# Sums of squares for nine RMS norms: four broadcast matmuls on pair sums instead of eight on single squares

**Trace summary.** One profiled execution on the slowest core, in us unless ns is written; L12 is line 12 of the kernel. 1 busy time (PEld: TensorE's weight loads), 2 busy tenths in 40 slices (PEclk: granted clock), 3 DMA queues, 4 the chain that ended last, 5 costly groups with the idle time before them and its releaser, 6 DMA issues.

```text
span 1006.6 us, 16952 instructions; the slowest of 8 cores (997.7 to 1006.6 us)
## 1 busy us (share of the span) xinstructions
PE 949.8 (94%) x5624; PEld 471.8 (47%) x5624; DVE 402.9 (40%) x663; ACT 389.0 (39%) x729; POOL 243.7 (24%) x332
## 2 busy tenths in 40 slices
PE   4798799999988989999999999999999999999998
PEld 2344355555557764444444444444444444444443
DVE  5355365555645654656765211122321221121111
ACT  4456566777668971265772111112000111111000
POOL 2367255555440015233541300000000000010000
PEclk9899999999999999999999999999999999999999
DMA  9799343333168899100611454550487245548381
GB/s 198 151 260 246 98 97 75 74 75 82 50 152 156 218 278 241 27 1 1 100 24 20 64 83 79 84 84 10 86 144 129 43 83 84 84 67 133 72 148 63
DMA packets 68212, 104.81 MB, mean 104 GB/s; under 512 B 28320, under 2 KB 39328, under 8 KB 65952
## 3 DMA queue, kind: packets, MB, share of 16 engines
q0 software_dynamic: 28672, 50.99, 34.5%
q1 hardware_dynamic: 38160, 44.22, 14.7%
q10 hardware_dynamic: 1296, 8.52, 2.4%
HBM read 142.13 MB, written 12.58 MB: 154 GB/s over the span
## 4 chain that ended last, share of the span: by engine, by line
PE 84%; DMA 4%; SPq 3%; issue 3%; ACT 3%; DVE 3%; ACTq 0%; POOL 0%; DVEq 0%; POOLq 0%
PE psall L412 16%; PE psall L754 15%; PE psall L731 15%; PE psall L721 15%; PE psall L562 5%; PE psall L626 3%; PE psall L573 2%; PE psall L528 2%; PE psall L510 2%; PE psall L532 2%; SPq L1572 2%; DMA arena<-w_in_t 2%; PE psall L590 1%; PE psall L434 1%; DMA arena<-xt 1%
## 5 line engine op out<-in xcount | busy, mean ns | idle before, releaser
L412 PE MATMUL psall<-arena 128*128 128x512 bf16 x1032 | 239.1, 385 | 9.2 <-DVE arena L1100 8.2
L731 PE MATMUL psall<-arena 128*128 128x512 bf16 x704 | 166.3, 379 | 1.9 <-DVE arena L1291 1.9
L721 PE MATMUL psall<-arena 128*128 128x512 bf16 x704 | 166.3, 379 | 0.0
L1353 DVE TENSOR_TENSOR arena<-arena,psall 128x512 bf16<-128x512 f32 x88 | 60.5, 687 | 242.8 <-PE psall L731 239.8
L412 PEld LDWEIGHTS psall<-arena 128*128 128x128 bf16 x1032 | 98.8, 99 | 120.3 <-issue 16.7
L754 PE MATMUL psall<-arena 128*128 128x512 bf16 x704 | 152.4, 379 | 2.4 <-DVE arena L1353 2.2
L1056 ACT ACTIVATE arena<-psall 128x512 f32<-128x512 f32 x88 | 52.5, 597 | 254.1 <-PE psall L721 254.1
L754 PEld LDWEIGHTS psall<-arena 128*128 128x128 bf16 x704 | 68.7, 98 | 86.2 <-issue 3.8
L731 PEld LDWEIGHTS psall<-arena 128*128 128x128 bf16 x704 | 68.8, 98 | 85.2 <-issue 2.3
L721 PEld LDWEIGHTS psall<-arena 128*128 128x128 bf16 x704 | 68.9, 98 | 83.1
L1472 POOL TENSOR_TENSOR arena<-arena 128x512 bf16<-128x512 f32 (+1 forms) x72 | 71.7, 1014 | 129.6 <-PE psall L590 58.5
(11 more groups left out here) (119 smaller groups left out, 944.3 us busy)
## 6 DMA issues: line engine op xcount, KB each, us to landing
arena<-w_gu_t POOLq DMA_DIRECT2D x22, 1024.0 KB, 9.9
arena<-w_d_t POOLq DMA_DIRECT2D x8, 1408.0 KB, 17.4
arena<-w_in_t ACTq DMA_DIRECT2D x8, 1024.0 KB, 13.1
arena<-xn SPq DMA_DIRECT2D x16, 512.0 KB, 4.8
arena<-xr SPq DMA_DIRECT2D x4, 2048.0 KB, 19.5
outT<-arena SPq DMA_DIRECT2D x32, 256.0 KB, 4.2
arena<-w_in_t SPq DMA_DIRECT2D x4, 1024.0 KB, 11.7
arena<-xt POOLq DMA_DIRECT2D x4, 1024.0 KB, 27.9
```

What stands on the lines that cost most here:

```text
L412: ins = pe.matmul(psb[bank], lhsT=xs(T, kc), rhs=wch[c][:, kc * 512:(kc + 1) * 512], start=kc == 0, stop=kc == 7)
L721: ins = pe.matmul(psb[2 + (2 * n) % 4], lhsT=w[:, kc * 512 + fl * 128: kc * 512 + fl * 128 + 128], rhs=hnh[:, kc * 1024 + t2 * 512: kc * 1 ...
L731: ins = pe.matmul(psb[3 + (2 * n) % 4], lhsT=w[:, kc * 512 + 256 + fl * 128: kc * 512 + 256 + fl * 128 + 128], rhs=hnh[:, kc * 1024 + t2 * ...
L1353: dve.tensor_tensor(out=actv[f][:, t2 * 512:(t2 + 1) * 512], in0=sgb[n % 2], in1=psb[3 + (2 * n) % 4], op=ALU.mult).then_inc(s_act, 1)
```

**Starting point.**

| what | before |
|---|---|
| time, median of 3 runs | 1009.09 us (1008.2 to 1009.4) |
| the profiled execution's own time | 1008.12 us |
| span of the slowest core | 1006.6 us |
| spans of the 8 cores | 997.7 to 1006.6 us |
| PE busy | 949.8 us, 94% of the span |
| PE weight loads | 471.8 us, 47% |
| VectorE busy | 402.9 us, 40% |
| ScalarE busy | 389.0 us, 39% |
| GpSimd busy | 243.7 us, 24% |

**Task.**

```python
def rms_norm(x, g):
    xf = x.astype(jnp.float32)
    y = xf * lax.rsqrt(jnp.mean(xf * xf, axis=-1, keepdims=True) + EPS)
    return (y * g.astype(jnp.float32)).astype(x.dtype)
...
        h = h + parallel_mixer(rms_norm(h, mix_norm_g[layer]), ...)
        h = h + memory_cross_attention(rms_norm(h, cross_norm_g[layer]),
                                       rms_norm(mem, mem_norm_g[layer]), ...)
        h = h + swiglu_ffn(rms_norm(h, ffn_norm_g[layer]), w_gate_up[layer], w_down[layer])
```

**Change tried.** GpSimd now writes each square in float32 into one of two tiles, and after every second square adds the two into a bfloat16 tile. PE sums four such tiles instead of eight. The first square of a pair waits for the add before it, and the add waits for its second square and for the matmul of the same pair in the norm before. The two float32 tiles and the four bfloat16 tiles lie where the eight bfloat16 tiles lay.

```diff
-        rsq = [view((6 + i if i < 6 else i - 4) * KB, 512, BF16) for i in range(8)]
+        rsq = [view((10 + i if i < 2 else i) * KB, 512, BF16) for i in range(4)]
+        sqf = [view((6 + 2 * i) * KB, 512, F32) for i in range(2)]
...
-                for kc in range(8):
-                    pe.wait_ge(s_nsq, 8 * i + kc + 1)
-                    pe.matmul(bank[:, 0:n], lhsT=ones, rhs=rsq[kc][:, 0:n], start=kc == 0, stop=kc == 7).then_inc(s_nmm, 1)
+                for j in range(4):
+                    pe.wait_ge(s_nsq, 4 * i + j + 1)
+                    pe.matmul(bank[:, 0:n], lhsT=ones, rhs=rsq[j][:, 0:n], start=j == 0, stop=j == 3).then_inc(s_nmm, 1)
...
-                act.wait_ge(s_nmm, 8 * (i + 1))
+                act.wait_ge(s_nmm, 4 * (i + 1))
...
             def square(name, kc, src, n=512):
-                i = NORM[name]
-                if i > 0:
-                    pool.wait_ge(s_nmm, 8 * (i - 1) + kc + 1)
-                pool.tensor_tensor(out=rsq[kc][:, 0:n], in0=src, in1=src, op=ALU.mult).then_inc(s_nsq, 1)
+                i, j = NORM[name], kc // 2
+                if 4 * i + j > 0:
+                    pool.wait_ge(s_nsq, 4 * i + j)
+                pool.tensor_tensor(out=sqf[kc % 2][:, 0:n], in0=src, in1=src, op=ALU.mult).then_inc(s_nsf, 1)
+                if kc % 2:
+                    if i > 0:
+                        pool.wait_ge(s_nmm, 4 * (i - 1) + j + 1)
+                    pool.wait_ge(s_nsf, 8 * i + kc + 1)
+                    pool.tensor_tensor(out=rsq[j][:, 0:n], in0=sqf[0][:, 0:n], in1=sqf[1][:, 0:n], op=ALU.add).then_inc(s_nsq, 1)
```

More of the change, by code:

```diff
@@ L316, in build_program @@
         s_S, s_exp, s_pt, s_pv, s_rdl, s_rd, s_fin = [sem("s_" + n) for n in ("S", "exp", "pt", "pv", "rdl", "rd", "fin")]
-        s_nsq, s_nmm, s_rsl, s_rsd, s_nrm = [sem("s_" + n) for n in ("nsq", "nmm", "rsl", "rsd", "nrm")]
+        s_nsf, s_nsq, s_nmm, s_rsl, s_rsd, s_nrm = [sem("s_" + n) for n in ("nsf", "nsq", "nmm", "rsl", "rsd", "nrm")]
         s_op, s_sum, s_mk, s_mksq, s_mkd, s_mkl, s_mkr, s_kc = [sem("s_" + n) for n in ("op", "sum", "mk", "mksq", "mkd", "mkl", "mkr", "kc")]
```

**Outcome.** The edit hardly moved the run time (+0.47%).

The kernel with the change is slower, by half a per cent. Over 23 runs of each it took 1015.51 us (median) against 1009.59 us; the ratio is 1.0047, 95% interval 1.0029 to 1.0065, or about 4.7 us of 1009.6. The medians take in the few runs in which some cores ran at a lower clock; the ratio leaves those out, so it is what counts. The forecast was 1002.8 us, range 1000.8 to 1005.8.

The account below looks back on a forecast made before the run. PE was taken as the bound between 375 and 590 us; 7.3 us spared less about 1 us of new waits and slowed VectorE left about 6.3 us: 1009.1 - 6.3 = 1002.8 us, range 1000.8 to 1005.8.

Parts of the forecast that it names:

- PE is the bound: Between 375 and 590 us PE's matmuls follow with few gaps, so halving the norm matmuls should save 7.3 us.
- a square in float32 and an add cost about 1.04 us each: GpSimd at 512 columns: adds and float32 outputs estimated to cost the same as a measured square, 1.04 us.
- two tight places: Memory's squares end at 382.5 us or later, PE wants them at 383.30; block x 0's near 397, against 397.81 less savings.
- About 1 us for new waits on PE: Allowance at the memory's norm and block x 0, and for VectorE slowed by busier GpSimd: about 1 us lost.
- The way to the other side that I named: Float32 GpSimd operations take 1.5 us; memory norm and x 0 each hold PE 4 to 5 us; about 1011; slower 0.04.

**Why the prediction was wrong.**

The main cause: the change gives GpSimd 36 more operations that read the core's memory, and VectorE's scalings of h, which read two tensors from that memory, are held up beside them. A wide scaling took 742 ns alone and 1527 ns in the mean where GpSimd's squares or adds covered it; the 72 scalings went from a mean of 832 to 1062 ns, from 56.2 to 72.8 us. VectorE's small operations that free banks for PE stand behind the scalings in its order, so on the slowest core PE's waits from 374 to 600 us rose from 8.0 to 18.0 us, and behind the longest of them (5.2 us) it lost another 2.8 us at half clock. Together 12.8 us, against 7.9 us spared: about 4.9 us slower by this sum, 4.7 us by the measured ratio of 1.0047. That the two agree so closely is in part luck, since the other cores lost 1.3 to 2.8 us to the clock; over all eight cores the stretch from the output projection to the first down product grew by 5.4 us in the mean (321.4 to 326.8 us).

It is shown by taking each side alone. With half of the sums and GpSimd as before, the kernel took 7.9 us less (1001.62 us). With adds that nobody reads beside the old sums, it took 9.6 us more (1019.08 us). With each add of the change replaced by a fill, which only writes, it took 4.7 us less than the kernel before (1003.46 us). A fill is shorter than an add (0.52 against 1.27 us), so that run shortens GpSimd's work too; with three fills in place of the add, longer than it, the time was the old one within noise (1011.38 us, ratio 1.0013), and scalings beside fills took 739 ns. How the time would divide between reading and mere length with a fill exactly as long as the add was not run.

The Trainium skill says the same on its page "SBUF — State Buffer", section "Who interferes with whom": a VectorE instruction with two inputs in the core's memory contends with a GpSimd instruction that reads there, not with one that only writes. The traces agree: 1527 ns beside squares and adds, 739 ns beside fills, 742 ns alone.

Point by point:

- That PE is the bound and that whatever it is spared comes off the end: right, and the size too, 7.3 us forecast and 7.9 us measured when it was tried alone.
- That a square in float32 and an add cost about 1.04 us each: right for the square; the add took 1.27 us.
- That GpSimd's longer work hides but for two tight places, the sums of the memory and of the first block: right as far as PE waits for GpSimd. No such wait stands on the slowest core, and one of 1.3 us on one other.
- About 1 us for new waits on PE and for VectorE slowed by the busier GpSimd: this is the step that failed. The term was named and guessed instead of sized. It came to 10.0 us more of waits, nearly all for VectorE, and 2.8 us of half clock on the slowest core. The kernel before already hinted at the price: there the scalings had a median of 744 ns and a most of 1543 ns, and the long ones lay beside squares.
- The way to the other side that I named, GpSimd so slow that it holds PE, gave about 1011 us, 2 us above the kernel before. A loss did come, but by another mechanism: GpSimd made VectorE late, and VectorE made PE late.

**What to carry to other kernels.**

Before work is moved to GpSimd, look at what VectorE runs at those times and where its operands lie. Here an operation with two inputs in the core's memory took twice as long beside GpSimd reads (742 to 1527 ns), and the cost landed on whoever waited for the next thing in VectorE's order. Its spread in the old trace (least, median and most of one line) warns before anything is built: where the most is twice the median and the long durations lie beside GpSimd, more work on GpSimd at that place has a price that must be worked out and not guessed. GpSimd operations that only write did not slow VectorE here (739 ns).

**What the runs showed of the hardware.**

- In the change the two engines mostly alternate: beside each other squares, adds and scalings each rise to about 1.5 us or a little more. In the run with unread adds there is one place where they do not, and a single scaling was held through three GpSimd operations in a row. VectorE's row and then GpSimd's there (start, length):

```profile
537.34 4.37 DVE L1250 SCALAR_TENSOR_TENSOR arena<-arena 128x512 bf16<-128x512 f32 x1
```

```profile
537.90 2.03 POOL L1473 TENSOR_TENSOR arena<-arena 128x512 bf16<-128x512 f32 x2
539.90 1.26 POOL L1478 TENSOR_TENSOR arena<-arena 128x512 bf16<-128x512 f32 x1
```

  It ended at 541.71, 0.55 us after the last of them, at six times its length of 0.74 us; each core of that run shows one such scaling. At other places of the same trace GpSimd's operations follow each other without a gap too, and the engines alternate (scalings of 1.52 to 1.57 us from 488 to 492 us), so what makes the difference stays open.
- An add of two float32 tiles takes longer on GpSimd than a square (1.27 against 1.04 us at 512 columns), though the square names two inputs as well; its two are the same tile, but no run shows that this is the reason. A fill of that size takes 0.52 us in float32 and in bfloat16.
- A wait of PE can cost more than its length. Where PE stood for 1.9 us ahead of the second up product (the kernel before and the run with half of the sums) the granted clock stayed at 1.00 on all cores, and the next 16 matmuls took 3.5 to 3.7 us. Where it stood for 2.4 us (one fill) the clock fell to 0.50 on six of eight cores, for 3.6 us (three fills) on seven, for 4.4 and 5.2 us (unread adds, the change) on all. Where it fell the 16 matmuls took 4.7 to 6.4 us.
